# Final RMS norm: scaling moved to ScalarE, gain product moved to GpSimd, gathers interleaved

## The edit

The gathers of five tiles are issued ahead; those of the other three come before the products of tiles 0, 1 and 2. VectorE keeps the two gated sums and the reciprocal, which now stands between the two sums of the next tile. ScalarE multiplies the row by the reciprocal with a Copy activation into `ya[t]`, behind its square and root of the same tile. GpSimd multiplies `ya[t]` by the gain in place, and the store waits for that.

```diff
--- before.py
+++ after.py
@@ -2737,6 +2737,7 @@
     y_in = [sem(f"y_in{t}") for t in range(NT)]
     stored = s.x_in
     summed, rooted, final = sem("summed6"), sem("rooted6"), sem("final")
+    inversed, normed = sem("inversed6"), sem("normed6")
     def sync(sp):
         sp.wait_ge(s.x_turned, NE)
         sp.dma_start(fg[:, :], a["g_final"].partition_broadcast(P)).then_inc(fg_in, 16)
@@ -2749,12 +2750,25 @@
     def gpsimd(pool):
         pool.memset(eps[:, :], EPS).then_inc(eps_set, 1)
         pool.wait_ge(s.rows_set, 1)
-        for t in range(NT):
+        def gather(t):
             for k, dst in enumerate((ya, yb)):
                 col = k * NT + t
                 pool.indirect_dma_start(dst[t][:, :], None, s.ys,
                                         bass.IndirectOffsetOnAxis(ap=s.row_of[:, col:col + 1].bitcast(U32), axis=0)
                                         ).then_inc(y_in[t], 16)
+
+        def gained(t):
+            pool.wait_ge(normed, t + 1)
+            pool.tensor_tensor(ya[t][:, :], ya[t][:, :], fg[:, :], ALU.mult).then_inc(final, 1)
+
+        AHEAD = 5
+        for t in range(AHEAD):
+            gather(t)
+        pool.wait_ge(fg_in, 16)
+        for t in range(NT):
+            if t + AHEAD < NT:
+                gather(t + AHEAD)
+            gained(t)
 
     def scalar(act):
         act.wait_ge(eps_set, 1)
@@ -2767,27 +2781,25 @@
             act.wait_ge(squared, NT + t + 1)
             nc.scalar.activation(rms[:, t:t + 1], ssq[:, t:t + 1], ACT.Sqrt, bias=eps[:, 0:1],
                                  scale=1.0 / DM).then_inc(rooted, 1)
+            act.wait_ge(inversed, t + 1)
+            nc.scalar.activation(ya[t][:, :], s.x2[t][:, :], ACT.Copy, scale=rms[:, t:t + 1]).then_inc(normed, 1)
 
     def vector(dve):
         link = chained(dve, s.dve_chain)
-        dve.wait_ge(fg_in, 16)
 
         def finish(t):
             dve.wait_ge(rooted, t + 1)
-            link(nc.vector.reciprocal(rms[:, t:t + 1], rms[:, t:t + 1]))
-            nc.vector.scalar_tensor_tensor(out=ya[t][:, :], in0=s.x2[t][:, :], scalar=rms[:, t:t + 1], in1=fg[:, :],
-                                           op0=ALU.mult, op1=ALU.mult).then_inc(final, 1)
+            nc.vector.reciprocal(rms[:, t:t + 1], rms[:, t:t + 1]).then_inc(inversed, 1)
 
         for t in range(NT):
             x2 = s.x2[t][:, :]
             dve.wait_ge(y_in[t], 32)
             link(nc.vector.scalar_tensor_tensor(out=x2, in0=ya[t][:, :], scalar=s.gates[:, 0, t:t + 1], in1=x2,
                                                 op0=ALU.mult, op1=ALU.add))
-            link(nc.vector.scalar_tensor_tensor(out=x2, in0=yb[t][:, :], scalar=s.gates[:, 1, t:t + 1], in1=x2,
-                                                op0=ALU.mult, op1=ALU.add))
-            nc.vector.engine_nop().then_inc(summed, 1)
             if t:
                 finish(t - 1)
+            nc.vector.scalar_tensor_tensor(out=x2, in0=yb[t][:, :], scalar=s.gates[:, 1, t:t + 1], in1=x2,
+                                           op0=ALU.mult, op1=ALU.add).then_inc(summed, 1)
         finish(NT - 1)
     return Engines(sync=sync, gpsimd=gpsimd, scalar=scalar, vector=vector)
```

## What the kernel has to compute

```python
def rmsnorm(x, g, eps=1e-6):
    xf = x.astype(jnp.float32)
    y = xf * lax.rsqrt(jnp.mean(xf * xf, axis=-1, keepdims=True) + eps)
    return (y * g.astype(jnp.float32)).astype(x.dtype)
...
    # out[t] = sum over the two chosen experts of gate * expert output row
    return x + hier_moe(h2, rgw, rgb, rew, reb, w1, w3, w2)
...
    return rmsnorm(x, final_norm_g)
```

## The kernel as it stood

| what | us |
|---|---|
| median of three runs (lowest to highest) | 1797.69 (1796.96 to 1798.66) |
| span of the profiled execution | 1792.2 |
| VectorE busy in the window 1763 to 1789 (26 us) | 25.21 |
| ScalarE busy there | 9.02 |
| GpSimd busy there | 6.18 |
| share of the DMA engines busy there | 0.78 |

### One profiled run, no edit

The page is one execution under the profiler, slowest core; times in us unless marked ns, Lnnn a source line. Parts: engine busy times, 40 slices in busy tenths (PEclk is TensorE's granted clock), DMA queues, the critical chain, the costliest instruction groups (busy, mean ns, idle before and its releaser), DMA issues. The chain is left out here.

```text
span 1792.2 us, 24027 instructions
## 1 busy us (share of the span) xinstructions
PE 1689.0 (94%) x8726; PEld 1270.9 (71%) x8726; DVE 1448.2 (81%) x2069; ACT 942.9 (53%) x1217; POOL 151.6 (8%) x131
## 2 busy tenths in 40 slices
PE   7999999999999989999999999979999999999990
PEld 7768887777777767777777778757777777777760
DVE  6687869989789978766537976689989999999987
ACT  6543121133444445555565531168777877777762
POOL 1100000000000000000000000021212212121103
PEclk9999999999999999999999999989999999999995
DMA  5102132123353412312315843389999999999947
GB/s 211 66 12 82 60 106 71 59 65 88 106 190 122 150 48 70 142 54 65 124 36 182 323 151 147 140 300 387 396 399 398 406 399 407 393 403 393 403 190 285
DMA packets 76897, 359.83 MB, mean 201 GB/s; under 512 B 8876, under 2 KB 11468, under 8 KB 50444
## 3 DMA queue, kind: packets, MB, share of 16 engines
q1 hardware_dynamic: 67228, 325.14, 48.7%
q0 software_dynamic: 5888, 20.97, 3.6%
q10 hardware_dynamic: 3696, 12.59, 1.8%
HBM read 301.63 MB, written 55.98 MB: 200 GB/s over the span
## 5 line engine op out<-in xcount | busy, mean ns | idle before, releaser
L2597 DVE TENSOR_TENSOR wa_lo<-wa,w_hi 128x2048 fp32r<-128x2048 f32 x127 | 287.5, 2286 | 11.4 <-ACT w_hi L2488 10.0
L2488 ACT ACTIVATE w_hi<-wa 128x2048 fp32r<-128x2048 f32 x126 | 241.0, 1915 | 62.6 <-PE psum L2421 36.5
L1545 PE MATMUL psum<-h_hi,w_hi 128*128 128x512 f32 x512 | 211.3, 413 | 5.3 <-ACT gate_out L1230 2.7
L1545 PE MATMUL psum<-h_hi,w_lo 128*128 128x512 f32 x512 | 204.9, 400 | 0.0
L1545 PE MATMUL psum<-h_lo,w_hi 128*128 128x512 f32 x512 | 202.8, 396 | 0.0
L172 DVE MAX8 top<-sel 128x8 f32<-128x384 f32 (+5 forms) x192 | 171.3, 892 | 4.8
L170 DVE MATCH_REPLACE8 sel<-top,sel 128x384 f32<-128x384 f32 (+5 forms) x192 | 168.1, 876 | 0.0
L2389 PE MATMUL psum<-w_hi,xT_hi 128*96 128x512 f32 x508 | 162.6, 401 | 3.6 <-DVE xT_lo L2613 1.9
L2605 DVE TENSOR_TENSOR wb_lo<-wd,w_hi 128x2048 fp32r<-128x2048 f32 x62 | 139.3, 2288 | 32.1 <-ACT w_hi L2498 32.1
L2389 PE MATMUL psum<-wa_lo,xT_hi 128*96 128x512 f32 x512 | 160.1, 394 | 0.0
L2389 PE MATMUL psum<-w_hi,xT_lo 128*96 128x512 f32 x508 | 158.9, 394 | 0.0
(11 more groups left out here) (397 smaller groups left out, 3321.1 us busy)
## 6 DMA issues: line engine op xcount, KB each, us to landing
wa<-expert_up SPq DMA_DIRECT2D x128, 1024.0 KB, 10.5
wd<-expert_down SPq DMA_DIRECT2D x64, 1024.0 KB, 10.6
w<-w_gate SPq DMA_DIRECT2D x32, 512.0 KB, 4.2
gate_pre<-gate_out SPq DMA_DIRECT2D x64, 256.0 KB, 3.0
gate<-gate_pre SPq DMA_DIRECT2D x32, 512.0 KB, 6.0
ys<-yo ACTq DMA_DIRECT2D x31, 384.0 KB, 6.9
w<-w_T SPq DMA_DIRECT2D x18, 512.0 KB, 3.7
ys<-zeros SPq DMA_DIRECT2D x7, 1152.0 KB, 5.9
```

The source lines that it names most:

```text
L1545: ins = nc.tensor.matmul(psum[:, 7, :], w[:, k, :], x[:, k, half * 512:(half + 1) * 512], start=(n == 0), stop=(n == BURST - 1))
L2488: nc.scalar.activation(hi_a(j, q, first).rearrange("p c m n -> p (c m n)"), wa[j][q][:, :, :, :].rearrange("p c m n -> p (c m n)"), ACT.Co ...
L2597: nc.vector.tensor_tensor(wa_lo[j][q][:, :, :, :].rearrange("p c m n -> p (c m n)"), wa[j][q][:, :, :, :].rearrange("p c m n -> p (c m n)" ...
```

## On the chip

The edit cost 0.64% of the run time.

The changed kernel took 1808.94 us (median of four runs, 1806.82 to 1810.26) against 1797.33 us for the kernel before on the same chip: ratio 1.0064, 95% interval 1.0051 to 1.0077. It is slower by 11.6 us.

What follows compares the result with a forecast made beforehand. GpSimd's line of gathers and products was to bound the tail: about 1797 us unhindered, 1806 us if about seven VectorE sums add 1.3 us each, less with partial exclusion. Predicted 1804 us, range 1796 to 1810.

Steps and rivals of the forecast that it cites:

- VectorE bounds the tail, and the change shortens its part to about 3.2 us a tile: Kernel's end: VectorE, about 4.0 us a tile, loses its third pass; the loop between engines then takes about 3.2 us.
- A product takes about 2.2 us: GpSimd's product replacing VectorE's third pass: estimated 2.0 to 2.8 us, 2.2 likeliest.
- Unhindered, GpSimd's line of gather issues and products would take back what VectorE gives: After about 1765.4 us, 5.2 us of gathers and 17.6 us of products end near 1788.2: about 1797 us.
- The two exclude each other, which adds about 9 us to GpSimd's line: GpSimd products against VectorE sums: about seven sums add 1.3 us each; GpSimd's line ends near 1797, time 1806 us.
- a partial exclusion: GpSimd products and VectorE sums exclude each other only in part, giving less than full exclusion's 1806 us.
- What follows the last pass stays at 3.1 us: Kernel's end: before the change, the last pass ends at 1789.12 us, 3.1 us before the span ends.
- No exclusion and a kernel at 1795.9 us, as the strongest other way: Product of 2.0 us without exclusion: only the loop and one last product bind, ending at 1787.3 us.

## Afterwards

### Why the direction was forecast rightly and the size too small

The main cause: GpSimd's product of two SBUF tensors (the row and the gain) and VectorE's gated sum with two SBUF inputs did not run at the same time. VectorE's sixteen sums were held 13.5 us in all: 34.0 us busy for what takes 20.5 us. The changed kernel took 1808.94 us, against 1797.33 us for the kernel before beside it. With the sums' second tensor read from PSUM instead, the products untouched, it took 1797.52 us; with a fill of nearly equal length in place of each product 1797.19 us, both against 1796.04 us for the kernel before beside them. The stage grew by less than 13.5 us because VectorE's third pass, 1.28 us for each of eight tiles, was gone from its line.

- *VectorE bounds the tail, and the change shortens its part to about 3.2 us a tile.* Right, slightly cautious: while no product ran, a tile took 2.96 us, against 4.04 us before (second sums starting 1764.50 and 1767.46 us in the kernel with all gathers issued ahead of the products).
- *A product takes about 2.2 us.* Nearly: 2.35 us undisturbed.
- *Unhindered, GpSimd's line of gather issues and products would take back what VectorE gives.* Right. In the kernel whose sums read PSUM, GpSimd's products stood idle for 0.1 us only, and its last stretch, from the first gather to the span's end, was 42.3 us against 42.7 us before; its time was 1.0003 of the kernel before. VectorE gave up one pass of 1.28 us a tile; GpSimd took on a product of 2.35 us a tile, besides sixteen gather issues of at least 0.93 us each. So the gain was turned into a new bound before any hindrance.
- *The two exclude each other, which adds about 9 us to GpSimd's line.* The exclusion was right; how it would be paid was not. The step took GpSimd as the one that waits, 1.3 us for each of seven sums. It was mostly the other way: of GpSimd's eight products two were stretched, to about 3.3 us each (20.6 us in all against 18.8), while five of VectorE's sums were held, one of them through two products. This stretched the loop in which VectorE's sum frees ScalarE's square and VectorE's reciprocal frees ScalarE's scaling, so that GpSimd afterwards waited 7.2 us for tiles that were not scaled yet. The two together, 1.8 + 7.2 us, come to the forecast's 9 us; since they arose another way, that is luck. From 1766.44 us to its end at 1800.71 us GpSimd's line is 20.6 us of products, 5.4 us of gather issues, 7.2 us of waiting and 1.0 us of gaps. The forecast had 17.6 + 5.2 + 9 = 31.8 us: the eight products were mis-sized (18.8 us undisturbed against 17.6), and so were the four gather issues with the gaps (6.4 us against 5.2). The stage grew by 10.2 us, where the forecast had about 8 (1806 us) and took off about 2 (1804 us) for a partial exclusion, which did not happen.
- *What follows the last pass stays at 3.1 us.* Missed, and worth 1.2 us. GpSimd's closing drain ends 4.0 us after its last product (1804.7 against 1800.71 us), and this now ends the span; SyncE had waited out the last store by 1803.6 us. In the four kernels in which GpSimd has the last pass the span ends 4.2 to 4.3 us after it; in the two in which VectorE has it, 3.1 us. The drain in the changed kernel (operation, duration in ns, start):

```profile
L243 POOLq DRAIN  x1: 6392/6392/6392, 1798.3 to 1798.3; - x1
```

- *No exclusion and a kernel at 1795.9 us, as the strongest other way.* It did not come. Even with the exclusion removed the times were 1797.2 and 1797.5 us.

The forecast of 1804 us was 6.3 us above the kernel before, and the measured difference is 11.6 us. The sign held and so did the range; the size was low by 3.9 us in the stage (10.2 against 6.3) and by 1.2 us behind it. The Trainium skill (SBUF — State Buffer, "SBUF: two separate sides") says of the pair of SBUF ports that both engines use that it is locked for a whole instruction, against a two-input VectorE operation only where GpSimd reads SBUF. The runs agree on each part: a sum of 1.28 us took 3.84 us beside a product, 1.27 us on average beside the fills, and 1.26 us beside a product when its second input was in PSUM.

It is not settled which engine goes first. The held sum that stands at 1766.06 us begins 0.38 us ahead of its product in the records, right behind a gather; the sum at 1786.17 us begins 0.16 us ahead of its product, which had come out of a wait, and there the product was the one stretched, to 3.33 us. Nor does a product always keep a held sum waiting through the next one: of the two products from 1777.56 us on, the second had its input ready 1.5 us before the first ended, and the sum waited for both; of the two from 1786.33 us on, the second had it ready 0.4 us before, and the held sum went between them. The records of starts don't decide it, and no run here varied it.

### What to carry to other kernels

Before moving an elementwise pass from VectorE to GpSimd, look at what VectorE runs at that time. In this kernel its passes read two SBUF tensors and the GpSimd product did too, and the work was added up and not overlapped, at GpSimd's price (2.35 us for a product that took 1.22 us on VectorE); the held time hid in the durations of VectorE's instructions. Two things let the engines overlap here: a VectorE operand in PSUM, and GpSimd work that reads nothing from SBUF (a fill). A GpSimd operation with one SBUF input was not run beside the sums. Sum up also all that the receiving engine already does in the stage: here the sixteen gather issues and eight products filled its line even without the hindrance.

### What the runs showed of the hardware

- Not every GpSimd instruction held VectorE off: a fill of 2.24 us and the gathers' issues never stretched a sum (1.26 to 1.30 us). But gather issues were stretched beside sums with two SBUF inputs, from 0.94 to as much as 1.90 us; with the second input in PSUM all sixteen took 0.93 to 0.98 us.
- There was no turn-taking between products whose inputs had been ready for 1.5 us or more: with all gathers issued ahead one VectorE sum was held 9.4 us, through four of them. Twice, where the next product's input had been ready for 0.4 us only, the sum went between.
- GpSimd's closing drain ended about 4.0 us after its last product or fill in all four kernels where GpSimd had the last pass, so there its last instruction was not the end.
- A product of two float32 tensors on GpSimd took 0.73 us for 256 and 2.35 us for 1024 elements per partition. If the cost is linear between the two, that is 2.1 ns for each further element and 0.19 us fixed (an estimate).
